# Side-by-side operand parts in two gate-and-up projections of a two-block f32 layer

## What was changed

The two operand parts lie next to each other in one tile (`parts`, and `parts3` for up3). In up1, and in the last 30 of the 44 slabs of up3, the rounded weights are multiplied by both parts in one matmul of 512 columns, and `lo` by the rounded part in one of 256 columns: 16 matmuls a slab instead of 24. The product comes out in two halves of a bank. ScalarE copies the left half to SBUF and VectorE adds the right half to it. In up1 GpSimd takes over the scaling of the gate and the subtraction that makes the second hidden part, and the seven sums it already did for the second block are laid between them. For the last 30 slabs of up3 the normalized operand is made first: GpSimd adds the parts and multiplies by the inverse root, ScalarE rounds it with the shift, VectorE makes the remainder, during slabs 4 to 12.

```diff
-    "rinv": dict(mix1=1, ffn1=2, pre2c=1, pre2x=4, post2=8, rows2=4, rows3=2),
+    "rinv": dict(mix1=1, ffn1=3, pre2c=1, pre2x=4, post2=8, rows2=5, rows3=2),
     "xg": dict(ffn1=2, pre2c=8, pre2x=6, mod2x=8, mod2c=8, rows2=2),
-    "nh": dict(mix1=8, ffn1=6, pre2c=8, pre2x=8, mod2x=4, mod2c=4, pre3=7),
-    "nl": dict(mix1=8, ffn1=6, pre2c=8, pre2x=8, mod2x=4, mod2c=4, pre3=7),
+    "nh": dict(mix1=8, ffn1=6, pre2c=8, pre2x=8, mod2x=4, mod2c=4, pre3=7, norm3=8),
+    "nl": dict(mix1=8, ffn1=6, pre2c=8, pre2x=8, mod2x=4, mod2c=4, pre3=7, norm3=8),
     "piece_made": dict(ffn1=6, pre2x=4, mod2x=4, mod2c=4, pre3=6),
...
+    for x in st["up3"][NORMED3:]:
+        x.cols = 2 * T
...
-        nl = keep("nl", [P, KD, 2 * T], F32R)
-        proj = place(0, "proj", [P, KD, 2 * T])
-        ygx = place(0, "ygx", [P, 2, D])
-        nh = keep("nh", [P, KD, 2 * T], F32R)
+        proj = place(16 * KB, "proj", [P, KD, 2 * T])
+        ygx = place(16 * KB, "ygx", [P, 2, D])
+        parts = keep("parts", [P, 2, KD, 2 * T], F32R)
+        nl, nh = parts[:, 0], parts[:, 1]
...
+        xn3 = place(44 * KB, "xn3", [P, KD, T])
+        parts3 = place(52 * KB, "parts3", [P, 2, KD, T], F32R)
...
         def hidden(x, q, half):
-            return H[:, 0, q, half, :] if x.cols <= T + 2 else H[:, :, q, half, :]
+            return H[:, :, q, half, :] if x.name == "up2" else H[:, 0, q, half, :]
...
+        def normed3(x):
+            return x.name == "up3" and x.j >= NORMED3
+
+        def side_by_side(x):
+            return x.name == "up1" or normed3(x)
+
+        def left_of(x):
+            return sg[:, x.j // 2 % 2, x.j % 2 * T:x.j % 2 * T + T]
 
...
-            gather("pre2c", lambda k: sqc[:, k, :], ric[:, :])
+            pool.wait_ge(sem("rinv"), since("rinv", "ffn1") + TURNS["rinv"]["ffn1"])
+            for q in range(KH):
+                g = st["up1"][2 * q]
+                gate = sg[:, q % 2, 0:T]
+                pool.wait_ge(bank_free[g.bank], g.use + 1)
+                pool.tensor_tensor(gate, gate, rinv[:, :], ALU.mult).then_inc(sem("gate_scaled"), 1)
+                pool.wait_ge(sem("hh_done"), q + 1)
+                pool.tensor_tensor(hidden(g, q, 1), gate, hidden(g, q, 0).bitcast(F32), ALU.subtract)\
+                    .then_inc(sem("hl_done"), 1)
+                if 11 <= q < 11 + TURNS["acc"]["pre2c"]:
+                    gather("pre2c", lambda k: sqc[:, k, :], ric[:, :], q - 10)
...
+            pool.wait_ge(sem("nl"), since("nl", "pre3") + TURNS["nl"]["pre3"])
+            pool.wait_ge(sem("rinv"), since("rinv", "rows2") + TURNS["rinv"]["rows2"])
+            for pair in range(4):
+                w = slice(2 * pair, 2 * pair + 2)
+                step(pool.tensor_tensor(xn3[:, w, :], nh[:, w, x_].bitcast(F32), nl[:, w, x_].bitcast(F32), ALU.add))
+                pool.tensor_tensor(xn3[:, w, :], xn3[:, w, :], rinv[:, :].unsqueeze(1).broadcast_to([P, 2, T]),
+                                   ALU.mult).then_inc(sem("xg_pool"), 1)
...
             def up(x):
                 q, base = x.j // 2, PAIRS[x.name]
-                if x.name != "up2" and x.j % 2 == 0:
+                if side_by_side(x):
+                    if x.j % 2 == 0 and base + q > 1:
+                        act.wait_ge(sem("hl_done"), base + q - 1)
+                    act.wait_ge(slab_used, x.s + 1)
+                    act.activation(left_of(x), ps[:, x.bank, 0:T], ACT.Copy).then_inc(sem("left_taken"), 1)
+                    split(x.s + HL)
+                    if x.name == "up1" and x.j % 2 == 0:
+                        act.wait_ge(sem("gate_scaled"), q + 1)
+                    else:
+                        act.wait_ge(bank_free[x.bank], x.use + 1)
+                    if x.j % 2 == 0:
+                        act.activation(sg[:, q % 2, 0:T], sg[:, q % 2, 0:T], ACT.Silu).then_inc(sem("gate_open"), 1)
+                    else:
+                        act.activation(hidden(x, q, 0), gate_tile(x, q), ACT.Copy).then_inc(sem("hh_done"), 1)
+                elif x.name == "up3" and x.j % 2 == 0:
                     split(x.s + HL)
                     act.wait_ge(bank_free[x.bank], x.use + 1)
                     act.activation(sg[:, q % 2, 0:T], sg[:, q % 2, 0:T], ACT.Silu,
-                                   bias=0.0 if x.name == "up1" else small[:, SHIFT3 + q % 2:SHIFT3 + q % 2 + 1])\
...
+                    if name == "up3" and 4 <= x.j < 4 + KD:
+                        k = x.j - 4
+                        act.wait_ge(sem("xg_pool"), 6 + k // 2 + 1)
+                        act.activation(parts3[:, 0, k, :], xn3[:, k, :], ACT.Identity, bias=shift_of("pre3", k))\
+                           .then_inc(sem("nh"), 1)
...
-                    after(step(dve.tensor_copy(rinv[:, :], ps[:, 7, 0:T])))
+                    dve.tensor_copy(rinv[:, :], ps[:, 7, 0:T]).then_inc(sem("rinv"), 1)
+                    m = {"up1": "ffn1", "up3": "rows2"}[x.name]
+                    dve.wait_ge(sem("rinv"), since("rinv", m) + TURNS["rinv"][m])
+                if side_by_side(x):
+                    dve.wait_ge(sem("left_taken"), x.j + 1 if x.name == "up1" else 2 * KH + x.j - NORMED3 + 1)
+                    o = dve.tensor_tensor(left_of(x), ps[:, x.bank, T:2 * T], left_of(x), ALU.add)
+                    if x.j % 2 == 0:
+                        o.then_inc(bank_free[x.bank], 1)
+                    else:
+                        k = step(o)
+                        dve.wait_ge(sem("gate_open"), (0 if x.name == "up1" else KH) + q + 1)
+                        after(k)
+                        dve.tensor_tensor(sg[:, q % 2, 0:T], sg[:, q % 2, 0:T], left_of(x), ALU.mult)\
+                           .then_inc(bank_free[x.bank], 1)
+                    if x.j:
+                        split(x.s + HL)
+                    if x.name == "up3" and x.j % 2:
+                        dve.wait_ge(sem("hh_done"), base + q + 1)
+                        dve.tensor_tensor(hidden(x, q, 1), gate_tile(x, q), hidden(x, q, 0).bitcast(F32),
+                                          ALU.subtract).then_inc(sem("hl_done"), 1)
...
+                if 5 <= x.j < 5 + KD:
+                    k = x.j - 5
+                    dve.wait_ge(sem("nh"), since("nh", "norm3") + k + 1)
+                    dve.scalar_tensor_tensor(parts3[:, 1, k, :], xn3[:, k, :], shift_of("pre3", k),
+                                             parts3[:, 0, k, :].bitcast(F32), ALU.add, ALU.subtract)\
+                       .then_inc(sem("nl"), 1)
...
+                    if side_by_side(x):
+                        if x.j == NORMED3 and x.name == "up3":
+                            pe.wait_ge(sem("nl"), since("nl", "norm3") + KD)
+                        h = x.s % HL
+                        both, n = (parts3, 0) if x.name == "up3" else (parts, 1)
+                        for k in range(KD):
+                            wk = slice(k * P, k * P + P)
+                            if x.name == "up1" and x.j == 0 and k % 2 == 0:
+                                pe.wait_ge(sem("nl"), since("nl", m) + PIECES_OF_PAIR[k // 2])
+                            mm(streams(ps[:, x.bank, :]), hi[:, h, wk], both[:, :, k, 0:T], start=k == 0, stop=False)
+                            o = mm(ps[:, x.bank, n * T:n * T + T], lo[:, h, wk], both[:, n, k, 0:T], start=False,
+                                   stop=k == KD - 1)
+                        o.then_inc(slab_used, 1)
+                        yield x
+                        continue
                     for k in range(KD):
                         if x.j == 0 and k % 2 == 0:
...
-                            pe.wait_ge(sem("nl"), since("nl", m) + PIECES_OF_PAIR[k // 2] + (m == "pre3"))
+                            pe.wait_ge(sem("nl"), since("nl", m) + PIECES_OF_PAIR[k // 2] + 1)
...
```

More of the change, by code:

```diff
@@ L158 @@
 SHIFT3 = 126
+NORMED3 = 14
 OUT_PARTS = ((0, 0, 512), (0, 512, 512), (1, 0, 512), (1, 512, 256), (1, 768, 256))
@@ L478, in gate_tile @@
         def gate_tile(x, q):
-            return sg[:, q % 2, 0:T] if x.cols <= T + 2 else streams(sg[:, q % 2, :])
+            return streams(sg[:, q % 2, :]) if x.name == "up2" else sg[:, q % 2, 0:T]
+        def normed3(x):
[4 more added lines that the diff above has]
+            return sg[:, x.j // 2 % 2, x.j % 2 * T:x.j % 2 * T + T]
         def shift_of(m, k):
@@ L532, in step, with gather @@
                 pool.wait_ge(sem("pool_step"), n)
[L534 to L542, removed]
+            def gather(m, tiles, to, k, per=1):
+                pool.wait_ge(sem("sq"), since("sq", m) + per * (k + 1))
+                if k > 1:
+                    pool.wait_ge(sem("acc"), since("acc", m) + k - 1)
+                pool.tensor_tensor(to, tiles(0) if k == 1 else to, tiles(k), ALU.add)\
+                    .then_inc(sem("acc"), 1)
             pool.wait_ge(slab_used, 2)
@@ L734, in up @@
                     act.activation(sg[:, q % 2, 0:T], sg[:, q % 2, 0:T], ACT.Silu,
```

(17 more changed lines are left out.)

## The program it belongs to

```python
def hybrid_layer(x, ...):                    # first block
    ...
    h = rmsnorm(x, norm_ffn)
    gate, up = jnp.split(h @ w_gate_up, 2, axis=-1)      # up1: 1024 -> 2 x 2816
    return x + (jax.nn.silu(gate) * up) @ w_down

def swiglu(x, w_in, w_out):
    gate, up = jnp.split(x @ w_in, 2, axis=-1)
    return (jax.nn.silu(gate) * up) @ w_out

def ffn_half(s, shift, scale, gate, g_pre, g_post, w_in, w_out):
    h = swiglu(modulate(rmsnorm_2(s, g_pre), shift, scale), w_in, w_out)
    return s + 0.5 * gate * rmsnorm_2(h, g_post)

def second_block(x, c, ctx, c_ctx, ...):
    mod_x = jnp.split((jax.nn.silu(c) @ w_ada[l] + b_ada[l])[:, None, :], N_MOD, axis=-1)
    ...
    xs = ffn_half(xs, ..., w_ff_in[l, 0], w_ff_out[l, 0])   # up2, both streams
    cs = ffn_half(cs, ..., w_ff_in[l, 0], w_ff_out[l, 0])
    ...                                                     # mixer
    xs = ffn_half(xs, mod_x[6], mod_x[7], mod_x[8], g[4], g[5], w_ff_in[l, 1], w_ff_out[l, 1])  # up3
```

## The kernel as it stood

| | before |
|---|---|
| device time, median of 3 runs | 1255.56 us (1255.16 to 1255.66) |
| span of the profiled execution | 1254.1 us |
| TensorE matmul busy | 1239.8 us, 99% |
| weight loads busy | 1092.3 us, 87% |
| VectorE busy | 883.6 us, 70% |
| ScalarE busy | 585.1 us, 47% |
| GpSimd busy | 97.9 us, 8% |
| chain that ended last | TensorE 88%, VectorE 6%, ScalarE 4% |

### Its profile

The page is one execution under the profiler, slowest core; times in us unless marked ns, Lnnn a source line. Parts: engine busy times, 40 slices in busy tenths (PEclk is TensorE's granted clock), DMA queues, the critical chain, the costliest instruction groups (busy, mean ns, idle before and its releaser), DMA issues.

```text
span 1254.1 us, 19335 instructions
## 1 busy us (share of the span) xinstructions
PE 1239.8 (99%) x7687; PEld 1092.3 (87%) x7687; DVE 883.6 (70%) x1444; ACT 585.1 (47%) x926; POOL 97.9 (8%) x98
## 2 busy tenths in 40 slices
PE   9999999999999999999999999999999999999998
PEld 8988999978888888887787998888789998999986
DVE  7986888888787777753425776367886686777744
ACT  7666545445622232222325752246345645544543
POOL 1221002001000000001100022001420000000000
PEclk9999999999999999999999999999999999999999
DMA  8544777676465578853242543333233554655552
GB/s 324 183 151 134 253 240 248 223 243 227 131 210 191 191 267 302 280 184 112 99 137 74 168 152 101 96 109 119 87 106 108 190 180 137 193 181 181 185 192 94
DMA packets 59609, 218.78 MB, mean 174 GB/s; under 512 B 6828, under 2 KB 7120, under 8 KB 58752
## 3 DMA queue, kind: packets, MB, share of 16 engines
q1 hardware_dynamic: 56592, 204.89, 48.7%
q0 software_dynamic: 2352, 11.76, 2.7%
q10 hardware_dynamic: 576, 0.90, 0.2%
HBM read 216.45 MB, written 1.07 MB: 173 GB/s over the span
## 4 chain that ended last, share of the span: by engine, by line
PE 88%; DVE 6%; ACT 4%; issue 2%; DMA 1%; SPq 0%; DVEq 0%; ACTq 0%
PE ps L2222 19%; PE ps L2223 19%; PE ps L2224 19%; PE ps L2270 4%; PE ps L2272 4%; PE ps L2271 4%; PE ps L2281 3%; PE ps L2283 3%; PE ps L2282 3%; ACT hi L721 1%; PE ps L2259 1%; PE ps L2258 1%; PE ps L2260 1%; PE ps L2832 1%; PE ps L2789 1%
## 5 line engine op out<-in xcount | busy, mean ns | idle before, releaser
L1360 DVE TENSOR_TENSOR lo<-raw,hi 128x1024 fp32r<-128x1024 f32 x314 | 386.6, 1231 | 239.1 <-ACT hi L721 235.7
L2222 PE MATMUL ps<-nh,hi 128*128 128x256 f32 (+2 forms) x1768 | 549.2, 311 | 2.1 <-DVE u L1521 0.7
L721 ACT ACTIVATE hi<-raw 128x1024 fp32r<-128x1024 f32 x314 | 332.4, 1059 | 468.5 <-PE ps L2224 275.4
L2224 PE MATMUL ps<-nl,hi 128*128 128x256 f32 (+2 forms) x1768 | 541.8, 306 | 0.0
L2223 PE MATMUL ps<-nh,lo 128*128 128x256 f32 (+2 forms) x1768 | 541.8, 306 | 0.0
L2222 PEld LDWEIGHTS ps<-nh,hi 128*128 128x128 f32 x1768 | 336.6, 190 | 32.6 <-issue 16.1
L2223 PEld LDWEIGHTS ps<-nh,lo 128*128 128x128 f32 x1768 | 336.8, 190 | 16.3 <-issue 1.2
L2224 PEld LDWEIGHTS ps<-nl,hi 128*128 128x128 f32 x1768 | 336.6, 190 | 15.4
L1347 DVE SCALAR_TENSOR_TENSOR raw<-raw,cvec 128x1024 f32<-128x1024 f32 x72 | 86.8, 1223 | 1.4
L2281 PE MATMUL ps<-hi,H 128*128 128x512 f32 x176 | 69.4, 394 | 0.2 <-DVE ygx L1859 0.2
L2270 PE MATMUL ps<-hi,H 128*128 128x512 f32 x176 | 68.9, 392 | 0.0
(11 more groups left out here) (395 smaller groups left out, 1396.3 us busy)
## 6 DMA issues: line engine op xcount, KB each, us to landing
raw<-in_up SPq DMA_DIRECT2D x132, 512.0 KB, 4.2
raw<-in_in SPq DMA_DIRECT2D x85, 512.0 KB, 3.5
raw<-in_w_ada SPq DMA_DIRECT2D x72, 512.0 KB, 4.5
raw<-in_down SPq DMA_DIRECT2D x66, 512.0 KB, 3.7
raw<-in_out SPq DMA_DIRECT2D x8, 512.0 KB, 3.6
raw<-in_hy_out SPq DMA_DIRECT2D x8, 512.0 KB, 3.5
raw<-in_da_out SPq DMA_DIRECT2D x8, 512.0 KB, 4.0
raw<-in_o SPq DMA_DIRECT2D x8, 512.0 KB, 3.5
```

The costliest lines, as they stand in the source:

```text
L721: act.activation(hi[:, h, 0:n], raw[:, r, 0:n], ACT.Copy).then_inc(hi_done, 1)
L1360: dve.tensor_tensor(lo[:, h, 0:w], raw[:, r, 0:w], hi[:, h, 0:w].bitcast(F32), ALU.subtract).then_inc(lo_done, 1)
L2222: mm(o, hi[:, h, wk], x_hi, start=first, stop=False)
L2224: return mm(o, hi[:, h, wk], x_lo, start=False, stop=last)
```

## Measured

Run time went up by 1.5%.

The changed kernel takes 1274.29 us (median of 4 runs, 1274.06 to 1276.11) against 1255.36 us for the kernel before (median of 4 runs measured beside them): 1.0154 times as long, 95% interval 1.0142 to 1.0167. It is slower by 18.9 us. The profiled execution's own time is 1274.43 us, its span 1272.3 us.

The account below looks back on a forecast made before the run. TensorE was taken to bound both projections; 4.6 us in up1 and 4.2 us in up3 make 8.8 us, less 3.5 us given back (3 and 0.5), so 5.3 us won: 1250.3 us, range 1246.5 to 1256.5.

Parts of the forecast that it names:

- what the matmuls save: Both gate-and-up projections: 0.10 us less a slab, 4.6 us over 44 slabs in up1; 4.2 us over 30 in up3.
- waits on the longer chain through ScalarE and GpSimd take some more: In up1: unsized waits on top of VectorE just keeping up; about 3 us given back there in all.
- holds of VectorE: In up1: GpSimd operations lengthen VectorE's by 0.53 us; three more per three slabs cost at most 1.6 us, half assumed.
- VectorE's demand: In up1: 7.4 us for three slabs and their riding slab, 8.33 us available afterwards; 8.2 us needed with half the holds.
- The rival that was named: In up1: every GpSimd operation holds VectorE 0.53 us, 9.0 us needed against 8.64, giving 1258.7 us; slower had chance 0.10.
- The two smaller terms: In up3: 4.2 us won over 30 slabs, about 0.5 us given back; for the projection behind up1 nothing was forecast.

## Looking back

### Why the prediction was wrong

**Outcome.** The forecast was 1250.3 us (1246.5 to 1256.5), faster with 0.76; measured were 1274.29 us, 18.9 us over the kernel before. By stage, in the profiled executions: the first gate-and-up projection +17.5 us (131.1 to 148.6), the projection behind it +1.3 us, the last gate-and-up projection -0.6 us.

**Right: what the matmuls save.** The forecast took 2.78 us a slab instead of 2.88 in the first projection and 2.92 in the last. Undisturbed slabs take 2.77 to 2.83 us. The last projection's final 30 slabs won 3.5 us where 4.2 were expected: before they took 2.90 us and not 2.92 (the forecast divided 90 us by 741 recorded matmuls, some fewer than ran), and the first of them took 3.08 us after the change. With VectorE's work on the riding slabs of the conditioning weights cut to 8 columns the first projection took 127.5 us, 3.6 us under before, where 4.6 were expected.

**The step that failed: "waits on the longer chain through ScalarE and GpSimd take some more".** The forecast gave back 3 us in the first projection for that and for holds of VectorE (its operations taking longer beside GpSimd's) together. It was 22 us (17.5 lost and 4.6 not won). VectorE's demand was summed and compared with the time it has, as if its work could be done whenever it is free. But GpSimd's scaling of the gate was put into a closed ring of engines that each work in a fixed order. VectorE adds the two halves; GpSimd scales, in 0.73 us when it starts ahead of VectorE's operation or alone and in 1.65 us, the median, when it starts behind one; ScalarE stands still until then for the SiLU, 55.2 us in the whole stage (with that wait gone 14.8 us for VectorE's add), and so copies the next slab's left half and rounds the next weights late; VectorE stands still for that copy, 18.2 us; TensorE stands still for VectorE's subtraction that makes `lo` (its weight loads 20.1 us).

**The main cause, shown.** With the SiLU made to wait for VectorE's add alone, and GpSimd's operation still done at the same place on a spare tile, the stage took 133.1 us instead of 148.6, and the kernel 1258.57 us instead of 1274.29. That one wait holds 15.5 of the 17.5 us. Some 1.5 us of them, by an estimate in the last section, came by way of a lower granted clock behind one standstill. Half of GpSimd's new work put back on VectorE had a like effect when it was the scaling (137.6 us) and none when it was the subtraction, for which nobody waits within a pair (148.9 us).

**What the ring needs to hurt.** Every third slab VectorE has some 2.5 us of work on a riding slab of the conditioning weights. It puts off its own add and lo subtraction, and the ring's standstills come on top. With that work cut to 8 columns the ring was all there, and the stage took 127.5 us. The hop was shorter then as well, 0.74 us in the median, so VectorE's time and the length of the hop are not told apart. With GpSimd's scaling cut to 8 of 256 columns, 1.11 us in the median, the stage took 139.3 us. Where the seven sums for the second block lie between its operations GpSimd is busier still, and there the slabs of 6.0 and 7.7 us stand.

**The rival that was named was the wrong one.** It said that every GpSimd operation holds VectorE by 0.53 us, which would give 1258.7 us. The holds are real: in the kernel before, 44 GpSimd operations that nobody waited for, 33 of them in the 95 us that were read, raised VectorE's busy time there from 81.8 to 88.9 us. But they cost that kernel nothing (131.1 us, 1255.89 us). They cost 8.0 us, 0.18 us each, where VectorE had no reserve: with the same matmuls as the change and all of up1's work on VectorE the stage took 136.0 us, and 144.0 us with such operations beside it. In the changed kernel they also lengthen the hop; that this is their main share is argued, not shown. The Trainium skill, in "SBUF — State Buffer", section "Who interferes with whom", says that VectorE and GpSimd share one pair of ports under an exclusive lock. The trace agrees as far as the lengths go, 1.65 against 0.73 us for GpSimd and, in the kernel before, 1.76 against 1.23 us for VectorE; what it does to the time hangs on who waits.

**What is left without that wait.** The stage then takes 133.1 us, 2.0 us over the kernel before and 6.6 us over what the matmuls' saving alone would give, twice the 3 us that were given back for everything, and the whole kernel, at 1258.57 us, would still lie above the range of the forecast. The rows point to VectorE's load: it was busy 89.6 of 95 us and TensorE's weight loads still waited 5.8 us for its lo subtractions, and with all of the work on VectorE and GpSimd out the stage took 136.0 us. No run takes this load away with the wait gone as well.

**The two smaller terms.** The last projection won 0.6 us in all, where the saving of 4.2 us less the 0.5 us given back would have left 3.7 us. 2.9 us were lost in four slabs: GpSimd's eight 512-column operations ran back to back and stretched VectorE's subtractions from 0.42 to 1.50 us and from 1.22 to 2.32 us. Started one behind each slab instead, with the first projection as before, they gave a kernel of 1253.66 us against 1255.29 us. And the projection behind the first one takes 1.3 us longer, which the forecast didn't have: its first slab took 4.01 us instead of 2.75. In every run with the side-by-side first projection that stage took 64.0 to 65.0 us, with GpSimd in the first projection or not, against 63.1 us. That the last pair's longer chain of copy, add, product and split does it is argued, not tested.

### What to carry to other kernels

Work moved to another engine is not priced by that engine's idle time but by who waits for it in order: if an in-order engine stands still for the result and also feeds the engine that made the input, the hop's length comes back at every turn in which someone is short of reserve. Move what nobody reads soon, as the subtraction here, and keep quick links inside the ring on the engine that is already there (137.6 us instead of 148.6 us here, though still more than the 131.1 us of before). Before trusting a saving on the bounding engine, subtract it from the time that its feeder has: here 0.1 us a slab was to be won with a feeder that was full to 86%, and no kernel with all of its work left in won it in the first projection. Spread GpSimd operations out beside such a feeder: that alone was worth 1.6 us in the last projection.

### What the runs showed of the hardware

- The same code ran at two paces. Slabs with both parts side by side took 2.77 us in some stretches and executions and 2.83 us in others: the last projection's final slabs took 2.77 us in nine of the profiled executions that had them and 2.82 to 2.83 us in three, with TensorE busy all the time and the granted clock at 1.00 in the windows read. Matmuls of 512 columns start 0.23 us, or 0.24 us, before the next. Over 30 slabs it is 1.6 us, nearly half of the saving, and it goes with two groups in the times of a kernel: with the first projection as before and GpSimd's operations in the last one spread out, ten executions took 1253.5 to 1254.1 or 1255.1 to 1255.4 us. The old form has it too: slabs of 24 matmuls in the last projection took 2.90 us in one profiled execution and 2.88 us in another, 0.8 us over 44 slabs and 0.6 us over 30, so that much of the 3.5 us that the last 30 slabs won can be this. What sets the pace stays open.
- A standstill can cost the clock. In the changed kernel, after 3.5 us from 235.5 us on in which TensorE was busy for 1.98 us, the granted clock of the next 6 us was 0.72 on average, part of it at the lower level of 1.2 GHz. It is within the slab of 7.7 us. From 240.53 to 243.74 us five pairs of matmuls started 0.64 us apart instead of 0.35 us, which cost 1.5 us by estimate. Without ScalarE's wait for GpSimd the granted clock stayed at 1.00. The rows give the window, its length, the busy us of TensorE, weight loads, VectorE, ScalarE and GpSimd with their counts, the granted clock, the DMA share and GB/s:

```profile
235.50:239.00 3.50, 1.98 (x12) 1.50 (x10) 3.40 (x6) 2.09 (x4) 2.48 (x2) 1.00 0.12 47
239.00:245.00 6.00, 4.47 (x17) 3.80 (x18) 4.25 (x6) 2.36 (x5) 2.03 (x2) 0.72 0.71 203
```

- Whoever started first kept its length, and the other one took longer. Of the 22 scalings by GpSimd in the changed kernel's first projection three ran with nothing of VectorE beside them and six started up to 0.44 us ahead of VectorE's lo subtraction: these nine took 0.72 to 0.75 us, and the subtractions up to 1.81 us instead of 1.22. Thirteen started 0.15 to 0.46 us behind an operation of VectorE that read two operands from SBUF, and took 1.64 to 1.72 us. Size counted for less: cut to 8 columns the scaling took 0.20 to 1.18 us. One pair of either order:

```profile
152.38 0.74 POOL L619 TENSOR_TENSOR sg<-sg,rinv 128x256 f32<-128x256 f32 x1
...
152.39 1.80 DVE L1419 TENSOR_TENSOR lo<-raw,hi 128x1024 fp32r<-128x1024 f32 x1 [0.24 <-ACT hi L761]
...
159.28 1.21 DVE L1419 TENSOR_TENSOR lo<-raw,hi 128x1024 fp32r<-128x1024 f32 x1
...
159.44 1.65 POOL L619 TENSOR_TENSOR sg<-sg,rinv 128x256 f32<-128x256 f32 x1 [2.64 <-DVE sg L1435]
```

- VectorE's add with one operand in PSUM was never longer beside GpSimd: 43 of them took 0.41 to 0.43 us in the first projection.
